# The last attention's positional queries and turned tiles, reordered and made narrower

## The chip, the core and the metric

The kernel runs on one core of a Trainium2 chip. The metric is the device time of one execution in microseconds (us), the median of several runs. TensorE multiplies matrices, VectorE and ScalarE (ACT) do element-wise work, GpSimd (POOL) does some of it too, and SyncE (SP) issues the transfers.

## The reference

Two blocks of two layers each are computed for 512 latent tokens and 256 context tokens of width 1024. The change concerns the last mixer alone, an attention with 16 heads over a compressed key and value ("mla"):

```python
q = (_rmsnorm(q_a, qa_norm) @ w_qb).reshape(B, L, MLA_HEADS, MLA_NOPE_DIM + MLA_ROPE_DIM)
q_nope, q_pe = q[..., :128], q[..., 128:]          # 128 and 64 wide
q_pe = _apply_rope(q_pe, cos, sin)                  # halves x1, x2: x1 cos - x2 sin, x1 sin + x2 cos
s = q_nope . k_nope + q_pe . k_pe                   # 512 queries x 768 keys
p = softmax(s * MLA_SCALE);  o = p @ v;  y = (o * silu(z)) @ w_out
```

## The kernel before, in words

All engines run one program each and hand over by semaphores. The function `mla` of each engine (TensorE from line 1225, ScalarE from 1875, VectorE from 2528) holds this attention. After a set-up a loop goes over the heads: `step(h, e, follow)` finishes head h and, where `follow` is set, prepares head n = h + 1. There are 16 steps, and the last has no follower. `e` is the parity of the head and picks one of two sets of buffers `MP[e]`.

Products that need more than the fast format's precision are made in three products each, of a high part (the value rounded to `fp32r`) and a low part (what the rounding left). ScalarE usually writes the high part, VectorE the low one, and helpers `three` (line 1247), `gate` (1290) and `scores` (1315) issue the three products. GpSimd makes the two parts of the gate's weight tile (`split_gates`, lines 532 and 534), two instructions of 128x1024, as soon as the tile has landed in `ringA`. SyncE loads a tile when the reading product of its predecessor has counted `readA` up (`load_A`, line 401): that product is the last of `gate`.

The scores of a head are 512 queries by 768 keys: four tiles u of 128 queries. PSUM has eight banks; banks 0 and 1 hold one tile's scores, banks 2 and 3 another's, banks 4 and 5 the turned (transposed) tile, bank 6 whatever product is small (queries, rotation, latent product, output), bank 7 the gate of the next head.

In one step TensorE issues, in this order: the gate's groups 0 to 3 of the next head, its folded weights (`fold_keys`, 1264), the scores of tiles 2 and 3, the next head's positional queries, turn 0 (six transposes, line 1334), gate group 4, the latent queries, turn 1, gate group 5, the rotation (line 1278), turn 2, gate groups 6 and 7, turn 3, the latent product (36 products of 256 columns, line 1247), the next head's scores of tiles 0 and 1 (12 products on line 1247 and 12 on 1315), the output (1321).

The positional queries of a head are 64 wide. Their product has them twice, in rows 0 to 63 and again in rows 64 to 127, because the positional part of the scores runs two query tiles side by side on the two halves of TensorE's rows (line 1314). ScalarE copies the product to `qp`; `rotate` multiplies its first 64 rows by a constant matrix `rot64` with entries 1 and -1, which swaps the halves of the 64 with their sign; VectorE's `rope_q` (2565; helper `rope`, lines 2227 and 2228) forms `qp * cos + rotated * sin` over 128 rows and 512 queries; ScalarE's `rotated` (1904) writes the high part, VectorE's `positional_low` (2574) the low one. The scores wait for the last of these (`ml_qpl`).

Each tile u goes: maxima (VectorE, 2579), exponential (ScalarE, 1915), normalise (VectorE, 2590 and 2592), turn u (TensorE, 1334), copy as high part (ScalarE, 1924), low part (VectorE, 2599). As one pair of banks takes all turned tiles, turn u + 1 waits until the low part of tile u has been read:

```python
if u > 0:
    pe.wait_ge(sem("ml_pl"), (h * 4 + u) * 2 + half - 1)
```

VectorE's order in a step is: normalise 0, the low weights, normalise 1, maxima 2 and 3, low 0, normalise 2, the queries' low part (2563), normalise 3, low 1, `rope_q`, low 2, `positional_low`, low 3, the next head's maxima 0 and 1, the output's product (2624). ScalarE's is: weights, the positional copy (1896), copy 0, exponential 2, the latent queries' copy (1900), exponential 3, copies 1 and 2, `rotated`, copy 3, the gate's Silu (1908), the latent product's copy (1943), the next head's exponentials 0 and 1.

Of the kernel before, what the change touches and what calls it, by code (L numbers as in the profile page):

```python
# [14 lines left out]
P = 128  # L15
# [9 lines left out]
HEAD = 64  # L25
# [64 lines left out]
def build(nc, streamA, streamB, streamC, x_in, ctx2_in, smalls_in, consts_in, lvl_in, sgu_in, out):  # L90
    with ExitStack() as ctx:
# [87 lines left out]
        def mla_read(h, k):  # L179
            return RA + START_A["mla"] + h * 2 + k + 1  # L180

        def turned(half):

            return ps[:, 4 + half, 0:3 * P].rearrange("p (n t) -> p n t", t=P)

        def gate_high(e):

# [55 lines left out]
        def odd_roped(hp):  # L243
# [10 lines left out]
        tk = carve()  # L254
        M = dict(og=tk(HEADS, LAT), qa=tk(2, LAT), qah=tk(2, LAT), kva=tk(T), kvah=tk(T), kpe=tk(T), kpeh=tk(T),
                 kvT=tk(NT, P), kvTh=tk(NT, P), p=tk(2, T), pT=tk(NT, LAT))
        MP = [dict(qp=tk(LAT), qph=tk(LAT), q=tk(LAT), qh=tk(LAT), z=tk(LAT), wv=tk(P)) for _ in range(2)]
        rb, rb_r = (v.rearrange("p s n -> p (s n)") for v in (ringB[:], ringB_r[:]))
        ML = dict(pT=rb_r[:, 0:3072].rearrange("p (a b) -> p a b", b=LAT), wc=rb_r[:, 3072:3328], wch=rb_r[:, 3328:3584],
                  wp=rb_r[:, 3584:3840], wph=rb_r[:, 3840:4096])  # L260
# [303 lines left out]
        def _(pe):  # L564
# [664 lines left out]
            def mla():  # L1229
# [43 lines left out]
                    pe.wait_ge(sem("ml_qp"), h + 1)  # L1273
                    queries(ML["wch"], ML["wc"]).then_inc(sem("ml_q_done"), 1)

                def rotate(h, e):
                    pe.wait_ge(sem("ml_ql"), h + 1)
                    nc.tensor.matmul(ps[:, 6, :], C("rot64")[0:HEAD, :], MP[e]["qp"][0:HEAD, :], start=True, stop=True) \
                        .then_inc(sem("ml_rot"), 1)

                def gate(h, e, lo, hi):
                    if lo == 0:
                        pe.wait_ge(sem("splitA"), gate_split(h))
# [14 lines left out]
                def scores(h, e, at):  # L1298
                    B = MP[e]
                    if at == 0:  # L1300
                        pe.wait_ge(sem("ml_qpl"), h + 1)
                    else:
                        pe.wait_ge(sem("ml_exp"), h * 4 + 2)
                    for j in range(2):
                        u = slice((at + j) * P, (at + j + 1) * P)
                        for t0, tn, half in pieces(T):
                            t = slice(t0, t0 + tn)
                            three(ps[:, 2 * j + half, 0:tn], rounded(B["qh"][:, u]), rounded(B["q"][:, u]),
                                  rounded(M["kvah"][:, t]), rounded(M["kva"][:, t]), True, False)
                    for t0, tn, half in pieces(T):  # L1310
                        t = slice(t0, t0 + tn)
                        for i, (q, k) in enumerate((("qph", "kpeh"), ("qph", "kpe"), ("qp", "kpeh"))):
                            for j in range(2):
                                r, u = slice(j * HEAD, (j + 1) * HEAD), slice((at + j) * P, (at + j + 1) * P)
                                mm = nc.tensor.matmul(ps[:, 2 * j + half, 0:tn], rounded(B[q][r, u]), rounded(M[k][r, t]),  # L1315
                                                      start=False, stop=i == 2, skip_group_check=True)
                    mm.then_inc(sem("ml_sc"), 2)
# [5 lines left out]
                def step(h, e, follow):  # L1323

                    n = h + 1

                    def turn(u):
                        pe.wait_ge(sem("ml_p"), h * 4 + u + 1)
                        for half in range(2):
                            if u > 0:  # L1330
                                pe.wait_ge(sem("ml_pl"), (h * 4 + u) * 2 + half - 1)
                            for c in range(3):
                                at = (3 * half + c) * P
                                mm = nc.tensor.transpose(turned(half)[:, c, :], M["p"][:, u % 2, at:at + P], ident)  # L1334
                            mm.then_inc(sem("ml_tr"), 1)

                    if follow:
                        gate(n, 1 - e, 0, 4)
                        fold_keys(n, 1 - e)
                    scores(h, e, 2)  # L1340
                    if follow:
                        positional(n)
                    turn(0)
                    if follow:
                        gate(n, 1 - e, 4, 5)
                        latent_queries(n)
                    turn(1)
                    if follow:
                        gate(n, 1 - e, 5, 6)
                        rotate(n, 1 - e)  # L1350
                    turn(2)
                    if follow:
                        gate(n, 1 - e, 6, 8)
                    turn(3)
                    if follow:
                        pe.wait_ge(sem("ml_rope"), n + 1)
                    else:
                        pe.wait_ge(sem("ml_free"), n)
                    for half in range(2):
                        pe.wait_ge(sem("ml_pl"), (h * 4 + 2 * half + 2) * 2)  # L1360
                        u = slice(half * CTX, (half + 1) * CTX)
                        for c in range(NT):
                            mm = three(ps[:, 6, u], rounded(M["kvTh"][:, c, :]), rounded(M["kvT"][:, c, :]),
                                       rounded(M["pT"][:, c, u]), ML["pT"][:, c, u], c == 0, c == NT - 1)
                    mm.then_inc(sem("ml_oc_done"), 1)
                    if follow:
                        scores(n, 1 - e, 0)
                    output(h, e)
# [13 lines left out]
                positional(0)  # L1382
                gate(0, 0, 7, 8)
                latent_queries(0)
                rotate(0, 0)
                pe.wait_ge(sem("ml_set_dve"), 6)
                scores(0, 0, 0)
                with pe.Fori(0, HEADS // 2 - 1) as g:
# [48 lines left out]
        def _(act):  # L1437
# [432 lines left out]
            def mla():  # L1870
# [22 lines left out]

                def positional(h, e):
                    act.wait_ge(readA, mla_read(h, 0))
                    nc.scalar.activation(MP[e]["qp"], ps[:, 6, :], ACT.Copy).then_inc(sem("ml_qp"), 1)

                def latent_queries(h, e):
                    act.wait_ge(sem("ml_q_done"), h + 1)
# [18 lines left out]
                def step(h, e, follow):  # L1918
                    n = h + 1

                    def copy_p(u):
                        for half in range(2):
                            act.wait_ge(sem("ml_tr"), (h * 4 + u) * 2 + half + 1)
                            nc.scalar.activation(rounded(M["pT"][:, 3 * half:3 * half + 3, u * P:(u + 1) * P]), turned(half), ACT.Copy) \
                                .then_inc(sem("ml_pt"), 1)

                    if follow:
                        weights(n, 1 - e)
                        positional(n, 1 - e)
                    copy_p(0)  # L1930
                    exps(h, 2)
                    if follow:
                        latent_queries(n, 1 - e)
                    exps(h, 3)
                    copy_p(1)
                    copy_p(2)
                    if follow:
                        rotated(n, 1 - e)
                    copy_p(3)
                    if follow:  # L1940
                        gate(n, 1 - e)
                    act.wait_ge(sem("ml_oc_done"), h + 1)
                    nc.scalar.activation(M["oc"], ps[:, 6, :], ACT.Copy).then_inc(sem("ml_oc"), 1)
                    if follow:
                        exps(n, 0)
                        exps(n, 1)
# [57 lines left out]
        def _(dve):  # L2004
# [524 lines left out]
            def mla():  # L2529
# [33 lines left out]
                    TT(rounded(MP[e]["q"]), ps[:, 6, :], plain(rounded(MP[e]["qh"])), ALU.subtract).then_inc(sem("ml_ql"), 1)  # L2563

                def rope_q(h, e):
                    q = MP[e]["qp"]
                    dve.wait_ge(sem("ml_rot"), h + 1)
                    rope(q, ps[:, 6, :], M["tmp"], cos, sin)
                    dve.drain()
                    TT(q, q, M["tmp"], ALU.add).then_inc(sem("ml_rope"), 1)  # L2570

                def positional_low(h, e):
                    dve.wait_ge(sem("ml_qph"), h + 1)
# [9 lines left out]
                def step(g, e, follow):  # L2583
# [10 lines left out]
                    def low(u):  # L2594
                        at = slice(u * P, (u + 1) * P)
                        for half in range(2):
                            n = slice(3 * half, 3 * half + 3)
                            dve.wait_ge(sem("ml_pt"), (h * 4 + u) * 2 + half + 1)
                            TT(ML["pT"][:, n, at], turned(half), plain(rounded(M["pT"][:, n, at])), ALU.subtract) \
                                .then_inc(sem("ml_pl"), 1)  # L2600

                    normalise(0)
# [4 lines left out]
                    maxima(h, 3)  # L2607
                    low(0)
                    normalise(2)
                    if follow:  # L2610
                        queries_low(n, 1 - e)
                    normalise(3)
                    low(1)
                    if follow:
                        rope_q(n, 1 - e)
                    low(2)
                    if follow:
                        positional_low(n, 1 - e)
                    low(3)
                    if follow:  # L2620
                        maxima(n, 0)
                        maxima(n, 1)
                    dve.wait_ge(sem("ml_o"), h + 1)
# [70 lines left out]
def make_consts(np):  # L2694
# [13 lines left out]
    put("rot128", rot)  # L2708
    rot = np.zeros((HEAD, P), np.float32)
    for m in range(HEAD):  # L2710
        if m < 32:
            rot[m + 32, [m, m + HEAD]] = -1
        else:
            rot[m - 32, [m, m + HEAD]] = 1
    put("rot64", rot)
    inv = np.float32(10000.0) ** (-np.arange(16, dtype=np.float32) / np.float32(16))
    t = np.arange(LAT)
# [5 lines left out]
    d = np.arange(P) % 32  # L2723
    ang = pos[d // 16] * inv[d % 16][:, None]
    put("cos64", np.cos(ang))
    put("sin64", np.sin(ang))
    q, k = np.arange(P)[:, None], np.arange(P)[None, :]
    put("maskl", np.where(k >= q, 0, NEG).astype(np.float32))
    put("maskr", np.where(k <= q, 0, NEG).astype(np.float32))
# [145 lines left out]
```

## Time and profile before

| what | us |
|---|---|
| median of three runs | 3581.41 |
| the three runs | 3583.78, 3581.41, 3579.53 |
| span of the profiled execution | 3582.1 |
| TensorE busy (products) | 3336.1 |
| VectorE, ScalarE, GpSimd busy | 1896.3, 1170.7, 1094.1 |

The profile is of one execution, and gives its span, from the first to the last instruction; no other time is given for that execution, and its span lies within the three runs. In the rows below a time with many digits, such as 3267.54, is in us from the start of the span; the number behind it is the duration. A start is recorded when an engine begins an instruction, and this includes waiting for a port; the time that an engine spent waiting for a semaphore before it stands in brackets, with what released it. Products overlap in TensorE, so that their durations add up to more than their spacing.

### The profile page before, as it was taken

The page shows a single profiled execution, that of the slowest core. Times are in us where ns is not written, and L with a number is a line of the kernel's source. Part 1 is how long each engine was busy: PE and PEld are TensorE (multiplying, and loading weights), DVE is VectorE, ACT ScalarE, POOL GpSimd, SP SyncE. Part 2 cuts the span into 40 slices and gives each one's busy share as a digit, 9 for nine tenths or more (in the row PEclk, how much of TensorE's full clock was granted, in tenths as well). Part 3 has the DMA queues.
Part 4 walks back from the last instruction along what each step waited for, and adds up shares of the span by engine and source line. Part 5 has one row for each costly group of instructions (what it writes and reads, how often), then busy time and mean ns, then how long its engine had stood idle before and what let it go on. Part 6 is the DMA issues. An engine that isn't in the chain of part 4 may idle for free.

```text
span 3582.1 us, 54335 instructions
## 1 busy us (share of the span) xinstructions
PE 3336.1 (93%) x21476; PEld 2761.1 (77%) x21476; DVE 1896.3 (53%) x2932; ACT 1170.7 (33%) x1886; POOL 1094.1 (31%) x716
## 2 busy tenths in 40 slices
PE   6998999999998878999999999999996997999988
PEld 4776788888886656777788888888885786777766
DVE  4454510002336664025757878787878343665656
ACT  3443211111224431111343433434342222555532
POOL 3331735455634045668600000000000541111135
PEclk8998999999999989999999999999997987999989
DMA  6222223233210024544311111111112111111112
GB/s 253 83 82 106 106 94 135 100 135 123 78 62 33 7 89 159 188 158 160 112 59 51 46 57 46 57 42 42 48 36 95 47 62 45 40 43 35 35 61 81
DMA packets 83008, 294.70 MB, mean 82 GB/s; under 512 B 8208, under 2 KB 10256, under 8 KB 81936
## 3 DMA queue, kind: packets, MB, share of 16 engines
q1 hardware_dynamic: 76096, 274.30, 21.9%
q10 hardware_dynamic: 6736, 17.83, 1.3%
q8 instruction: 138, 2.26, 0.3%
q14 instruction: 38, 0.31, 0.0%
HBM read 275.32 MB, written 16.78 MB: 82 GB/s over the span
## 4 chain that ended last, share of the span: by engine, by line
PE 76%; DVE 14%; DVEq 4%; ACT 3%; issue 2%; DMA 1%; SPq 0%; ACTq 0%
PE ps L579 32%; PE ps L712 17%; PE ps L1247 5%; DVE arena L2431 2%; PE ps L688 2%; DVEq L2422 2%; DVE rstd L2437 2%; DVE arena L2427 2%; DVE arena L2421 2%; PE ps L1290 2%; PE ps L951 1%; DVE arena L2418 1%; PE ps L1315 1%; PE ps L1171 1%; PE ps L1334 1%
## 5 line engine op out<-in xcount | busy, mean ns | idle before, releaser
L509 POOL TENSOR_TENSOR ringB_r<-ringA,consts 128x1024 fp32r<-128x1024 f32 (+1 forms) x260 | 410.8, 1589 | 1858.5 <-PE ps L1171 1019.4
L579 PE MATMUL ps<-x_r,ringB_r 128*128 128x512 f32 (+1 forms) x2616 | 732.9, 350 | 14.9 <-DVE a_r L2013 14.9
L579 PE MATMUL ps<-x_r,ringA_r 128*128 128x512 f32 (+1 forms) x2616 | 739.9, 352 | 3.4 <-DVE rstd L2437 2.5
L512 POOL TENSOR_TENSOR ringA_r<-ringA,ringB_r 128x1024 fp32r<-128x1024 f32 (+1 forms) x260 | 507.9, 1963 | 28.5
L579 PEld LDWEIGHTS ps<-x_r,ringB_r 128*128 128x128 f32 x2616 | 415.6, 189 | 91.2 <-issue 25.1
L579 PEld LDWEIGHTS ps<-x_r,ringA_r 128*128 128x128 f32 x2616 | 414.3, 189 | 74.1 <-DVE rstd L2437 6.0
L579 PE MATMUL ps<-a_r,ringA_r 128*128 128x512 f32 x1472 | 377.5, 337 | 0.0
L712 PE MATMUL ps<-a_r,ringB_r 128*128 128x512 f32 (+1 forms) x1440 | 358.8, 357 | 17.0 <-DVE a_r L2125 10.9
L2201 DVE TENSOR_TENSOR arena<-arena,ps 128x768 f32 (+1 forms) x44 | 36.1, 821 | 585.1 <-PE ps L579 372.3
L579 PE MATMUL ps<-a_r,ringB_r 128*128 128x512 f32 (+1 forms) x1144 | 345.0, 356 | 0.0
L712 PEld LDWEIGHTS ps<-a_r,ringB_r 128*128 128x128 f32 x1440 | 237.2, 189 | 61.7 <-DVE a_r L2125 16.6
L2125 DVE TENSOR_TENSOR a_r<-arena,a_r 128x768 fp32r<-128x768 f32 (+1 forms) x120 | 178.6, 1528 | 179.8 <-ACT a_r L1571 179.8
L579 PEld LDWEIGHTS ps<-a_r,ringA_r 128*128 128x128 f32 x1472 | 224.5, 188 | 33.0
L712 PE MATMUL ps<-a_r,ringA_r 128*128 128x512 f32 x720 | 217.5, 356 | 0.0
L579 PEld LDWEIGHTS ps<-a_r,ringB_r 128*128 128x128 f32 x1144 | 189.6, 190 | 30.3
L712 PE MATMUL ps<-arena_r,ringB_r 128*128 128x512 f32 (+1 forms) x768 | 195.0, 363 | 7.4 <-DVE arena_r L2125 7.3
L1571 ACT ACTIVATE a_r<-arena 128x768 fp32r<-128x768 f32 (+1 forms) x120 | 82.8, 731 | 274.9 <-PE ps L712 274.0
L1247 PE MATMUL ps<-arena_r 128*128 128x256 f32 (+1 forms) x768 | 147.5, 318 | 9.2 <-DVE arena_r L2574 6.5
L712 PEld LDWEIGHTS ps<-arena_r,ringB_r 128*128 128x128 f32 x768 | 128.7, 191 | 32.9 <-issue 8.5
L2125 DVE TENSOR_TENSOR arena_r<-arena,arena_r 128x768 fp32r<-128x768 f32 (+1 forms) x64 | 89.5, 1427 | 107.0 <-ACT arena_r L1571 107.0
L532 POOL TENSOR_TENSOR x_r<-ringA,consts 128x1024 fp32r<-128x1024 f32 x16 | 30.9, 1928 | 376.6 <-DMA ringA<-streamA 376.6
L1247 PEld LDWEIGHTS ps<-arena_r 128*128 128x128 f32 x768 | 122.9, 193 | 20.1 <-issue 7.3
(359 smaller groups left out, 5602.4 us busy)
## 6 DMA issues: line engine op xcount, KB each, us to landing
ringA<-streamA SPq DMA_DIRECT2D x232, 512.0 KB, 3.5
arena<-streamC SPq DMA_DIRECT2D x136, 512.0 KB, 6.8
ringB<-streamB SPq DMA_DIRECT2D x100, 512.0 KB, 3.5
x_scratch<-x ACTq DMA_DIRECT2D x8, 1024.0 KB, 6.6
x<-x_in SPq DMA_DIRECT2D x2, 3072.0 KB, 11.9
x<-x_scratch SPq DMA_DIRECT2D x3, 2048.0 KB, 8.7
a<-streamC SPq DMA_DIRECT2D x8, 512.0 KB, 12.5
x_scratch<-x ACTq DMA_DIRECT2D x2, 1536.0 KB, 7.4
```

Source lines behind the costliest of these rows:

```text
L509: nc.gpsimd.tensor_tensor(high_r[:, high_slot, t], ring[:, slot, t], ones[:, 0:1].broadcast_to([P, n]), ALU.mult)
L512: last = nc.gpsimd.tensor_tensor(ring_r[:, slot, t], ring[:, slot, t], high_r[:, high_slot, t].bitcast(F32), ALU.subtract)
L579: mm = nc.tensor.matmul(ps[:, bank + half, 0:tn], wk, src[:, k, t], start=k == 0 and i == 0, stop=k == DC - 1 and i == 2)
L688: mm = nc.tensor.matmul(ps[32 * j:32 * j + 32, b, at:at + 256], spad[:, vec, 2 * t + k, :], ring[:, t, k, r * 256:(r + 1) * 256], start=t ...
L712: mm = nc.tensor.matmul(ps[:, 2 * n + half, 0:tn], w, src[:, t], start=k == 0 and i == 0, stop=k == nk - 1 and i == 2)
L1247: mm = nc.tensor.matmul(out, w, src, start=start and i == 0, stop=stop and i == 2, skip_group_check=True)
L1290: mm = nc.tensor.matmul(ps[:, 7, :], w, src[:, k, 0:LAT], start=k == 0 and i == 0, stop=k == DC - 1 and i == 2)
L1571: nc.scalar.activation(out_ring(name, p, chunk.shape[-1])[0], chunk, ACT.Copy).then_inc(sem("out_high"), 1)
L2125: TT(low, chunk, high.bitcast(F32), ALU.subtract).then_inc(sem("out_low"), 1)
L2421: TT(halves(H["ql"][:, p, :], h), halves(B["q"], h), P_queries, ALU.mult).then_inc(sem("hg_lvl"), 1)
L2422: dve.drain()
L2427: TT(S_keys, S_keys, both_ways(P_, 0, T + 2 * h - 1, h, True), ALU.mult)
```

## The change

The positional weights' second copy is laid out turned by 32 places, so that one product has the plain queries in rows 0 to 63 and the swapped ones in rows 64 to 127; the sign moves into the `sin64` constant. The rotation product goes. The product is copied to a new buffer `qr`. `qp` and `qph` get 256 columns: rows 0 to 63 hold query tiles 0 and 2, rows 64 to 127 tiles 1 and 3, so that `rope_q` is four operations of 64x256 and a sum of 128x256. Turned tiles 2 and 3 go to banks 0, 1 and 2, 3, where scores have been read by their exponential, and their turns wait no more for a low part. In the orders, exponential 3 comes before the latent queries' copy, normalise 3 before the queries' low part, and the rope with its high and low part comes behind all turned tiles.

```diff
-        def turned(half):
+        def turned(u, half):
-            return ps[:, 4 + half, 0:3 * P].rearrange("p (n t) -> p n t", t=P)
+            bank = 4 + half if u < 2 else 2 * (u - 2) + half
+            return ps[:, bank, 0:3 * P].rearrange("p (n t) -> p n t", t=P)
+
+        def row_half(v, i):
+            return v.rearrange("p (u i t) -> p u i t", i=2, t=P)[:, :, i, :]
...
-        MP = [dict(qp=tk(LAT), qph=tk(LAT), q=tk(LAT), qh=tk(LAT), z=tk(LAT), wv=tk(P)) for _ in range(2)]
+        MP = [dict(qr=tk(LAT), qp=tk(LAT // 2), qph=tk(LAT // 2), q=tk(LAT), qh=tk(LAT), z=tk(LAT), wv=tk(P)) for _ in range(2)]
...
-                def rotate(h, e):
-                    pe.wait_ge(sem("ml_ql"), h + 1)
-                    nc.tensor.matmul(ps[:, 6, :], C("rot64")[0:HEAD, :], MP[e]["qp"][0:HEAD, :], start=True, stop=True) \
-                        .then_inc(sem("ml_rot"), 1)
...
-                                r, u = slice(j * HEAD, (j + 1) * HEAD), slice((at + j) * P, (at + j + 1) * P)
+                                r, u = slice(j * HEAD, (j + 1) * HEAD), slice(at // 2 * P, (at // 2 + 1) * P)
...
-                            if u > 0:
-                                pe.wait_ge(sem("ml_pl"), (h * 4 + u) * 2 + half - 1)
+                            if u == 1:
+                                pe.wait_ge(sem("ml_pl"), h * 8 + half + 1)
...
-                        gate(n, 1 - e, 5, 6)
-                        rotate(n, 1 - e)
+                        gate(n, 1 - e, 5, 7)
                     turn(2)
                     if follow:
-                        gate(n, 1 - e, 6, 8)
+                        gate(n, 1 - e, 7, 8)
                     turn(3)
                     if follow:
-                        pe.wait_ge(sem("ml_rope"), n + 1)
+                        pe.wait_ge(sem("ml_ql"), n + 1)
...
                     exps(h, 2)
+                    exps(h, 3)
                     if follow:
                         latent_queries(n, 1 - e)
-                    exps(h, 3)
                     copy_p(1)
                     copy_p(2)
+                    copy_p(3)
                     if follow:
                         rotated(n, 1 - e)
-                    copy_p(3)
-                    if follow:
                         gate(n, 1 - e)
...
                 def rope_q(h, e):
-                    q = MP[e]["qp"]
-                    dve.wait_ge(sem("ml_rot"), h + 1)
-                    rope(q, ps[:, 6, :], M["tmp"], cos, sin)
+                    q, tmp = (v.rearrange("p (u t) -> p u t", t=P) for v in (MP[e]["qp"], M["tmp"][:, 0:LAT // 2]))
+                    plain_rows, turned_rows = slice(0, HEAD), slice(HEAD, P)
+                    dve.wait_ge(sem("ml_qp"), h + 1)
+                    for i, rows in enumerate((plain_rows, turned_rows)):
+                        TT(q[rows], row_half(MP[e]["qr"], i)[plain_rows], row_half(cos, i)[plain_rows], ALU.mult)
+                        TT(tmp[rows], row_half(MP[e]["qr"], i)[turned_rows], row_half(sin, i)[turned_rows], ALU.mult)
                     dve.drain()
-                    TT(q, q, M["tmp"], ALU.add).then_inc(sem("ml_rope"), 1)
+                    TT(MP[e]["qp"], MP[e]["qp"], M["tmp"][:, 0:LAT // 2], ALU.add).then_inc(sem("ml_rope"), 1)
...
                     normalise(2)
+                    normalise(3)
                     if follow:
                         queries_low(n, 1 - e)
-                    normalise(3)
                     low(1)
+                    low(2)
+                    low(3)
                     if follow:
                         rope_q(n, 1 - e)
-                    low(2)
-                    if follow:
                         positional_low(n, 1 - e)
-                    low(3)
-                    if follow:
                         maxima(n, 0)
                         maxima(n, 1)
```

## Rows read from the trace of the kernel before

**Rows 1.** Busy time by engine over the loop: PE, PEld, DVE, ACT, POOL, then clock.
```profile
3040.00:3440.00 400.00, 382.55 (x2285) 303.38 (x2283) 237.00 (x479) 206.35 (x390) 55.79 (x26) 1.00 0.12 40
```

**Rows 2.** TensorE in order of time, one step: start, duration, line, tiles, count, wait.
```profile
3266.97 0.82 PE L1334 MATMUL ps<-consts,arena 128*128 128x128 f32 x6
3267.54 0.47 PE L1290 MATMUL ps<-x_r 128*128 128x512 f32 x1
...
3268.55 1.12 PE L1278 MATMUL ps<-arena,consts 64*128 64x512 f32 x2
3270.23 1.01 PE L1334 MATMUL ps<-consts,arena 128*128 128x128 f32 x6 [0.56 <-DVE ringB_r L2599]
3271.00 0.48 PE L1290 MATMUL ps<-x_r 128*128 128x512 f32 x1
...
3272.24 0.40 PE L1290 MATMUL ps<-x_r,ringA_r 128*128 128x512 f32 x1
...
3273.89 0.36 PE L1247 MATMUL ps<-arena_r 128*128 128x256 f32 x1
...
3278.16 2.40 PE L1247 MATMUL ps<-arena_r 128*128 128x256 f32 x13
```

**Rows 3.** ScalarE in order of time, the same step.
```profile
3259.96 0.41 ACT L1892 ACTIVATE ringB_r<-ringA 128x256 fp32r<-128x256 f32 x1
...
3267.82 0.90 ACT L1915 ACTIVATE arena<-ps,st 128x768 f32<-128x768 f32 x1
...
3268.72 0.86 ACT L1924 ACTIVATE arena_r<-ps 128x384 fp32r<-128x384 f32 x2
```

**Rows 4.** VectorE in order of time, the same step.
```profile
3269.62 1.02 DVE L2599 TENSOR_TENSOR ringB_r<-ps,arena_r 128x384 fp32r<-128x384 f32 x2
3270.55 0.68 DVE L2227 TENSOR_TENSOR ringB<-ps,consts 128x512 f32<-128x512 f32 x1
3271.15 0.68 DVE L2228 TENSOR_TENSOR arena<-arena,consts 128x512 f32<-128x512 f32 x1
```

**Rows 5.** VectorE earlier in that step, an operation of 256 columns.
```profile
3260.75 0.42 DVE L2559 TENSOR_TENSOR ringB_r<-ringA,ringB_r 128x256 fp32r<-128x256 f32 x1
3261.08 0.16 DVE L2590 RECIPROCAL st<-st 128x1 f32<-128x1 f32 x1
```

**Rows 6.** The set-up in order of time, VectorE and GpSimd.
```profile
3031.12 2.44 POOL L532 TENSOR_TENSOR x_r<-ringA,consts 128x1024 fp32r<-128x1024 f32 x1 [25.73 <-DMA ringA<-streamA]
3031.13 0.68 DVE L2228 TENSOR_TENSOR arena<-arena,consts 128x512 f32<-128x512 f32 x1
3031.89 2.22 DVE L2570 TENSOR_TENSOR arena<-arena,ringB 128x512 f32<-128x512 f32 x1
3033.70 2.61 POOL L534 TENSOR_TENSOR ringA_r<-ringA,x_r 128x1024 fp32r<-128x1024 f32 x1
...
3034.81 2.06 DVE L2574 TENSOR_TENSOR arena_r<-arena,arena_r 128x512 fp32r<-128x512 f32 x1 [0.70 <-ACT arena_r L1904]
```

**Rows 7.** A last gate product and GpSimd's instructions, in order of time, two steps.
```profile
3192.70 0.40 PE L1290 MATMUL ps<-x_r,ringA_r 128*128 128x512 f32 x1
...
3196.71 1.89 POOL L532 TENSOR_TENSOR x_r<-ringA,consts 128x1024 fp32r<-128x1024 f32 x1 [21.93 <-DMA ringA<-streamA]
...
3276.43 1.89 POOL L532 TENSOR_TENSOR x_r<-ringA,consts 128x1024 fp32r<-128x1024 f32 x1 [22.16 <-DMA ringA<-streamA]
3278.47 2.39 POOL L534 TENSOR_TENSOR ringA_r<-ringA,x_r 128x1024 fp32r<-128x1024 f32 x1
```

**Rows 8.** Busy time and clock, as rows 1: scores in loop, last step and set-up.
```profile
3259.20:3262.72 3.52, 3.52 (x27) 2.86 (x25) 1.45 (x4) 0.89 (x3) 0.00 (x0) 1.00 0.00 0
3444.66:3449.74 5.08, 5.08 (x25) 4.03 (x25) 0.98 (x3) 0.00 (x0) 0.00 (x0) 0.66 0.03 12
3037.01:3043.23 6.22, 6.22 (x25) 4.99 (x25) 0.00 (x0) 0.97 (x1) 0.00 (x0) 0.52 0.00 0
```

**Rows 9.** All runs of line 532: duration min, median, max, first and last start.
```profile
L532 POOL TENSOR_TENSOR x_r<-ringA,consts x16: 1892/1894/2443, 2996.7 to 3382.6; 128x1024 fp32r<-128x1024 f32 x16
```

More of the change, by code:

```diff
@@ L1329, in turn @@
                         for half in range(2):
-                            if u > 0:
-                                pe.wait_ge(sem("ml_pl"), (h * 4 + u) * 2 + half - 1)
+                            if u == 1:
+                                pe.wait_ge(sem("ml_pl"), h * 8 + half + 1)
                             for c in range(3):
                                 at = (3 * half + c) * P
-                                mm = nc.tensor.transpose(turned(half)[:, c, :], M["p"][:, u % 2, at:at + P], ident)
+                                mm = nc.tensor.transpose(turned(u, half)[:, c, :], M["p"][:, u % 2, at:at + P], ident)
                             mm.then_inc(sem("ml_tr"), 1)
@@ L1384, in mla @@
                 latent_queries(0)
-                rotate(0, 0)
                 pe.wait_ge(sem("ml_set_dve"), 6)
@@ L1895, in positional @@
                     act.wait_ge(readA, mla_read(h, 0))
-                    nc.scalar.activation(MP[e]["qp"], ps[:, 6, :], ACT.Copy).then_inc(sem("ml_qp"), 1)
+                    nc.scalar.activation(MP[e]["qr"], ps[:, 6, :], ACT.Copy).then_inc(sem("ml_qp"), 1)
                 def latent_queries(h, e):
@@ L1923, in copy_p @@
                             act.wait_ge(sem("ml_tr"), (h * 4 + u) * 2 + half + 1)
-                            nc.scalar.activation(rounded(M["pT"][:, 3 * half:3 * half + 3, u * P:(u + 1) * P]), turned(half), ACT.Copy) \
+                            nc.scalar.activation(rounded(M["pT"][:, 3 * half:3 * half + 3, u * P:(u + 1) * P]), turned(u, half), ACT.Copy) \
                                 .then_inc(sem("ml_pt"), 1)
@@ L2598, in low @@
                             dve.wait_ge(sem("ml_pt"), (h * 4 + u) * 2 + half + 1)
-                            TT(ML["pT"][:, n, at], turned(half), plain(rounded(M["pT"][:, n, at])), ALU.subtract) \
+                            TT(ML["pT"][:, n, at], turned(u, half), plain(rounded(M["pT"][:, n, at])), ALU.subtract) \
                                 .then_inc(sem("ml_pl"), 1)
@@ L2710, in make_consts @@
     for m in range(HEAD):
[L2711 to L2714, printed above, removed]
+        rot[(m + 32) % HEAD, [m, m + HEAD]] = 1
     put("rot64", rot)
@@ L2725, in make_consts @@
     put("cos64", np.cos(ang))
-    put("sin64", np.sin(ang))
+    put("sin64", np.where(np.arange(P)[:, None] % HEAD < 32, -np.sin(ang), np.sin(ang)))
     q, k = np.arange(P)[:, None], np.arange(P)[None, :]
@@ L2817 @@
         wb[:, :, k * P:(k + 1) * P] = qb[k, :, :, 0:P].transpose(1, 2, 0)
-        for at in (0, HEAD):
-            wb[:, :, 640 + k * P + at:640 + k * P + at + HEAD] = qb[k, :, :, P:].transpose(1, 0, 2)
+        for at, places in ((0, np.arange(HEAD)), (HEAD, (np.arange(HEAD) + 32) % HEAD)):
+            wb[:, :, 640 + k * P + at:640 + k * P + at + HEAD] = qb[k, :, :, P:][:, :, places].transpose(1, 0, 2)
     wb[:, :, 384:512] = kvb[:, :, 0:P].transpose(1, 2, 0)
```

## The prediction

> **What bounds the kernel now.** I read the busy time over the last attention's loop first, then one step of it on each engine in order of time, then GpSimd's rhythm. Over 400 us of the loop TensorE is busy 382.55 us at full granted clock, VectorE 237, ACT 206 and GpSimd 56 [rows 1]. So TensorE sets the pace, and only its own work and the few waits in its order can give time back. A step lasts 26.54 us: four steps lie between GpSimd's line 532 at 3276.43 and its last run at 3382.6, and it runs once a step [rows 7, 9].
>
> **What the change takes away.** Rows 2 are the stretch that it rewrites. Gate group 5 starts at 3267.54, the rotation (two passes, 1.12 us) at 3268.55, turn 2 at 3270.23 after 0.56 us of waiting for VectorE's low part, the latent product at 3273.89: 6.35 us. New order: groups 5 and 6 take 1.47 (six gate products start within 1.24 us, 3271.00 to 3272.24, and the last holds TensorE 0.23), so turn 2 starts at 3269.01. It writes score banks that the exponential has read, and its tile was normalised before. A turn takes 0.57 (3266.97 to 3267.54), and the third product of a group starts 0.54 after the first (1.24 less three spacings). So group 7's last product starts at 3270.13, turn 3 at 3270.37, and TensorE is free at 3270.94.
>
> **The queues that it reorders.** ACT: exponential 3 now comes before the latent queries' copy, but cannot start before turn 1 has ended (3267.79), and so stays at 3267.82; the copy takes the place of the first turned tile's at 3268.72 and ends at 3269.32 [rows 3]. VectorE: the queries' low part starts where tile 1's low part starts now, 3269.62 [rows 4], and holds the queue 0.60, as line 2227 does. Six low parts follow at 0.465 each (two take 0.93, 3269.62 to 3270.55); tile 1's second half starts at 3270.69, takes 0.55 and ends at 3271.24. There the product can start. So TensorE waits 0.3 us, and the stretch is 3.76 us against 6.35: **2.6 us less**. The product lasts 4.39 us as now (3273.89 to 0.12 behind the start of its last product, 3278.16), and ends at 3275.69.
>
> **What is now late.** The next scores need both parts of the positional queries. These used to be ready under the product; now the rope starts behind the last low part, at 3270.22 + 6 x 0.465 = 3273.01. A 256-wide tensor-tensor takes 0.42, and 0.33 from start to start [rows 5]; half-height ones have no row, and I price them alike. Four: 3273.01, .34, .68 and 3274.01, the last done at 3274.43. A drain costs 0.08 (3031.81 to 3031.89, rows 6), so the sum runs from 3274.51 to 3274.93. ACT's copy takes 0.41 [rows 3], the low part 0.42, each hand-over some 0.05: done at 3275.85, scores at 3275.93. Undisturbed, the scores start 2.35 us before the 3278.28 of now, and a step is 2.35 us shorter.
>
> **The collision.** The rope's five operations and the positional low part now read two tensors from SBUF. The set-up of this stage shows what GpSimd does to such operations [rows 6]: one, 512 wide, of a size that takes 0.68 alone [rows 4], took 2.22 behind GpSimd's line 532, and another 2.06 behind line 534; each ended 0.55 after the GpSimd instruction. Line 532 took 2.44 instead of 1.89 behind the VectorE operation that started with it. One holds the other off for a whole instruction. In the loop this costs nothing now: GpSimd works from 3276.43 to 3280.86 [rows 7], when VectorE is through with this stretch. But GpSimd's start hangs on the last gate product, which frees the tile to be reloaded: 4.01 to 4.19 us from the one's start to the other's (3192.70 to 3196.71, 3272.24 to 3276.43) [rows 2, 7]. That product moves to 3270.13, so GpSimd arrives at 3274.14 to 3274.32, **ahead of the sum at 3274.51**.
>
> Then line 532 gets in behind the fourth rope operation and ends at 3276.16. The sum slips in between the two GpSimd instructions (256 wide: 0.29 behind the first one's end, 0.55 less 256 elements) and ends at 3276.45. Line 534 runs from 3276.30 for 2.39. ACT's copy ends at 3276.90, and the low part behind it waits for line 534 and ends at 3278.98. With hand-over and refill the scores start at 3279.16, **0.88 us later than now**.
>
> TensorE has been idle for 3.4 us by then, and its clock is the next price. In the last step it idles 2.35 us before the scores (from 3442.31, the output's end), and the stretch of 24 score products then took 5.08 us against 3.52 in the loop, at a mean granted clock of 0.66: the 1.2 GHz level for most of it, where the loop has 2.4 [rows 8]. That is 1.56 us. Bounds: nothing (0.56 idle in each step leaves the clock at 1.00, rows 1 and 2), and 2.7 us (the set-up's scores behind a longer idle, 6.22 us at 0.52, rows 8). I take 1.56, the nearest gap.
>
> **The sum.** Line 532 runs 16 times [rows 9]: two before the set-up's third, and thirteen inside steps, one in each of the first thirteen. So of the 15 steps with a follower 13 collide: 13 x (0.88 + 1.56) = +31.7. Two are free: 2 x -2.35 = -4.7. Set-up: without the rotation (1.12) and its hand-over the rope is over when GpSimd arrives at 3031.12; only the low part waits, for line 532 to 3033.0, and scores start at 3033.4 against 3037.01: -3.6. The last step has the same two waits for low parts and no rope: -2.4, by the loop's price. Total +21. The profiled execution has a span of 3582.1 against a median of 3581.4 of the three runs; I forecast **3603 us**.
>
> **Rivals.**
> - *The rope is slower than its size.* Its operations change their first partition from one to the next, which no VectorE row here does. At 0.42 from start to start (no overlap) the fourth starts at 3274.27, most often behind GpSimd's arrival. Then the fourth takes the gap (3276.42), the sum waits for line 534 (3278.95), copy and low part end at 3279.87: scores 1.74 later, idle 4.3 us, the clock's price between 1.56 and 2.7, say 2.1. 13 x 3.84 - 10 = +40: 3622 us.
>  The Trainium skill (VectorE: DVE Perf Modes, section on two Vector instructions with no wait between them) has this as a model: an instruction that starts in another quadrant of partitions than the previous one is held until every earlier one has finished. By that rule the second to fourth operations are held, and the time is 3622; no row here shows it.
> - *GpSimd is late: the other side.* The place is the sum, at 3274.51. If it goes first, only the low part waits, for line 532 that is itself put off: it ends at 3276.95, scores start at 3277.08, 1.2 us earlier than now, after 1.4 us of idle, which I price at no clock. 13 x -1.2 - 10.7 = -26: 3555. It decides from where GpSimd arrives 0.0 to 0.2 us later than I have it. For it: line 2228, recorded 0.01 behind line 532, still went first [rows 6], so GpSimd seems to ask somewhat after its recorded start, and the late steps have 0.2 us to spare. Against: the rope has nothing in hand either.
> - *The lock does not bite these operations* (half the partitions): 15 x -2.35 - 6 = -41: 3540. Against it: sum and low part are full height.
> - *The collision happens but the clock stays.* 13 x 0.88 - 10.7 = +1: 3583. For it: TensorE is dense around the gap. Against: 2.35 us sufficed.
>
> **Chances.** Forecast 0.40, slow rope 0.23, clock stays 0.11, GpSimd late 0.18, no lock 0.08. A difference under 0.2% (7 us) is about what a measurement of this kernel cannot tell from none. Slower: 0.40 + 0.23 = 0.63. Same: 0.11. Faster: 0.26. The range reaches down to where GpSimd is late and up past the slow rope: 3553 to 3626; the lock-free case and the upper clock price in every step stay outside. The slower cases alone span 3594 to 3626.
>
> **What would show it.** Right: in the first thirteen steps TensorE idle for about 3.4 us before the scores, ended by the positional low part; that part recorded at 2 us instead of 0.42 and ending just behind line 534; the sum near 1.9 us; granted clock 0.5 behind the gap; steps near 29 us, and near 24.2 where GpSimd has no work. Slow rope: the fourth rope operation long too. Wrong: a sum of 0.42 in every step and steps of 24 to 25.5 us would mean that GpSimd came late or did not disturb; steps of 27.5 at a clock of 1.00, that only the clock's price fell away. The rotation (line 1278) and turns 2 and 3's waits for low parts should be gone in every case.

## The result, and the profile after

The changed kernel takes 3626.7 us (median of four runs, 3622.9 to 3629.9) against 3582.6 for the kernel before: a ratio of 1.012, 95% interval 1.0109 to 1.0132. It is 44 us slower. The direction and the mechanism were forecast; the size was not: 3603 was said, half of this loss, and 3626.7 lies just above the range.

The profiled execution spans 3621.1 us, 39.0 more than before. It is the shortest of the four runs (3622.9), so this account is of 39 us and not of the whole 44. The loop shows what became of TensorE; this row is the busy time by engine over the same stretch as [rows 1], with the clock third from the end:

```profile
3040.00:3440.00 400.00, 349.58 (x1990) 289.97 (x1989) 250.40 (x449) 172.53 (x345) 56.26 (x26) 0.90 0.11 34
```

TensorE is busy 349.6 of 400 us instead of 382.6, and its mean granted clock is 0.90 instead of 1.00. The waits in the loop, from 3080 to 3480 us (who waited for what, us in total, times, longest), have one new name for TensorE. The low parts' waits on line 1334 are gone, and TensorE now waits for the positional low part (line 2574). This stretch holds twelve of the thirteen steps in which GpSimd has a tile to split, and one without:

```profile
PEld ps L1252 <- DVE arena_r L2574: 48.6, 13, 4.2
PE ps L1252 <- DVE arena_r L2574: 45.9, 13, 4.0
```

One step in order of time, VectorE and GpSimd (GpSimd's lines 532 and 534 are 537 and 539 here; 2567 and 2568 are the rope's products, 2570 its sum, 2574 the positional low part):

```profile
3268.23 0.40 DVE L2567 TENSOR_TENSOR arena<-arena,consts 64x256 f32<-64x256 f32 x1
3268.65 0.42 DVE L2568 TENSOR_TENSOR ringB<-arena,consts 64x256 f32<-64x256 f32 x1
3269.08 0.42 DVE L2567 TENSOR_TENSOR arena<-arena,consts 64x256 f32<-64x256 f32 x1
3269.43 1.90 POOL L537 TENSOR_TENSOR x_r<-ringA,consts 128x1024 fp32r<-128x1024 f32 x1 [26.18 <-DMA ringA<-streamA]
3269.52 2.08 DVE L2568 TENSOR_TENSOR ringB<-arena,consts 64x256 f32<-64x256 f32 x1
3271.46 2.34 POOL L539 TENSOR_TENSOR ringA_r<-ringA,x_r 128x1024 fp32r<-128x1024 f32 x1
3271.68 2.41 DVE L2570 TENSOR_TENSOR arena<-arena,ringB 128x256 f32<-128x256 f32 x1
3274.57 0.42 DVE L2574 TENSOR_TENSOR arena_r<-arena,arena_r 128x256 fp32r<-128x256 f32 x1 [0.48 <-ACT arena_r L1902]
```

The four products start 0.42, 0.43 and 0.44 apart, not 0.33. GpSimd gets in before the fourth, which lasts 2.08 us and ends 0.27 behind line 537. The sum lasts 2.41 and ends 0.29 behind line 539. This is the slow-rope rival's case. Another step shows the forecast's order of events:

```profile
3180.22 0.42 DVE L2568 TENSOR_TENSOR ringB<-arena,consts 64x256 f32<-64x256 f32 x1
3180.23 2.17 POOL L537 TENSOR_TENSOR x_r<-ringA,consts 128x1024 fp32r<-128x1024 f32 x1 [25.81 <-DMA ringA<-streamA]
3180.72 1.96 DVE L2570 TENSOR_TENSOR arena<-arena,ringB 128x256 f32<-128x256 f32 x1
3182.54 2.34 POOL L539 TENSOR_TENSOR ringA_r<-ringA,x_r 128x1024 fp32r<-128x1024 f32 x1
3183.16 2.00 DVE L2574 TENSOR_TENSOR arena_r<-arena,arena_r 128x256 fp32r<-128x256 f32 x1 [0.48 <-ACT arena_r L1902]
```

Here the fourth product starts 0.01 before GpSimd and is free, and GpSimd's line 537 is put off by it (2.17 instead of 1.89); the sum (1.96) and the positional low part (2.00) wait. TensorE's idle time before the scores tells the two apart: 3.44 to 3.49 us in five of the thirteen steps, 3.91 to 4.03 in eight. The end of it on TensorE, a step of either kind (line 1252 issues the scores, 1321 the output behind the 24 of them):

```profile
3185.22 3.70 PE L1252 MATMUL ps<-arena_r 128*128 128x512 f32 x12 [3.49 <-DVE arena_r L2574]
3190.11 1.13 PE L1321 MATMUL ps<-ringB,arena 128*128 128x512 f32 x2
...
3275.04 4.21 PE L1252 MATMUL ps<-arena_r 128*128 128x512 f32 x12 [3.96 <-DVE arena_r L2574]
3280.95 1.13 PE L1321 MATMUL ps<-ringB,arena 128*128 128x512 f32 x2
```

The 24 score products take 4.9 to 6.3 us, 5.7 in the mean of the thirteen steps, instead of 3.5. In the second of the two the mean granted clock is 0.55, so most of the stretch ran at the lower level (1.2 GHz):

```profile
3275.04:3280.95 5.91, 5.91 (x24) 4.73 (x24) 0.00 (x0) 3.16 (x4) 0.00 (x0) 0.55 0.00 0
```

In the two steps where GpSimd has no tile to split, TensorE idles 0.38 and 0.32 us, and the scores of the last of them start 24.66 us after those of the one before.

### The profile page after: what moved, and what is told of

It reads as the page before. It is cut to its first block, busy times and chain, and to the rows that moved or that the text cites. A ratio compares the mean times of both kernels' runs of the same rounds, so it can differ in the third digit from the quotient of the medians.

```text
span 3621.1 us, 54285 instructions
## 1 busy us (share of the span) xinstructions
PE 3345.7 (92%) x21444; PEld 2782.5 (77%) x21444; DVE 1928.5 (53%) x2964; ACT 1159.8 (32%) x1886; POOL 1091.3 (30%) x716
## 4 chain that ended last, share of the span: by engine, by line
PE 72%; DVE 18%; DVEq 5%; ACT 3%; issue 2%; DMA 1%; SPq 0%; ACTq 0%
PE ps L584 31%; PE ps L717 17%; PE ps L1252 4%; DVE arena L2428 3%; DVE arena L2424 2%; DVEq L2419 2%; PE ps L693 2%; DVE rstd L2434 2%; DVE arena L2418 2%; PE ps L1290 2%; DVE arena L2415 1%; PE ps L1315 1%; PE ps L956 1%; PE ps L1176 1%; PE ps L1166 1%
## 5 line engine op out<-in xcount | busy, mean ns | idle before, releaser
L1252 PE MATMUL ps<-arena_r 128*128 128x256 f32 (+1 forms) x768 | 173.3, 356 | 62.0 <-DVE arena_r L2574 57.8
L1252 PEld LDWEIGHTS ps<-arena_r 128*128 128x128 f32 x768 | 140.7, 218 | 82.6 <-DVE arena_r L2574 52.7
```

The costliest lines, as they stand in the source:

```text
L1252: mm = nc.tensor.matmul(out, w, src, start=start and i == 0, stop=stop and i == 2, skip_group_check=True)
```

## The experiments

All runs stand beside runs of the kernel before on the same chip, whose median was 3582.3 for the first four and 3583.9 for the last four. Differences to the changed kernel are between chips whose kernels before agree within 1.6 us.

**e1: the rope's four products with one first partition.** It leaves out the swap between the halves of the rows, so that the positional queries are not the real ones.

```diff
-                    for i, rows in enumerate((plain_rows, turned_rows)):
-                        TT(q[rows], row_half(MP[e]["qr"], i)[plain_rows], row_half(cos, i)[plain_rows], ALU.mult)
-                        TT(tmp[rows], row_half(MP[e]["qr"], i)[turned_rows], row_half(sin, i)[turned_rows], ALU.mult)
+                    for i in range(2):
+                        to_q, to_tmp = (q, tmp) if i == 0 else (sq[:, k, 0:LAT // 2].rearrange("p (u t) -> p u t", t=P) for k in range(2))
+                        r = slice(0, P if i == 0 else HEAD)
+                        TT(to_q[r], row_half(MP[e]["qr"], i)[r], row_half(cos, i)[r], ALU.mult)
+                        TT(to_tmp[r], row_half(MP[e]["qr"], i)[r], row_half(sin, i)[r], ALU.mult)
```

> The changed kernel with the rope's four products all starting at partition 0: the first two 128 rows high, the last two 64 rows high, into scratch (so the lower half of the rope is not right: it leaves out the swap between the two halves of rows). Theory A (an operation whose first partition differs from the one before it gets no overlap): starts 0.33 us apart for all four, also the 64-high ones, so the fourth is ahead of GpSimd and lasts 0.4; only the sum waits for GpSimd's first instruction, and the positional low part (2 us) for its second. Scores about 0.5 to 0.9 us earlier per colliding step than in the changed kernel, in all 3610 to 3620 us. Theory B (64-high operations are slow by themselves): starts of third and fourth 0.42 apart, the fourth 2.1 us long, 3627 us as the changed kernel.

Measured: 3595.0 us (3591.1 to 3608.1, seven runs), ratio 1.0044 (1.0031 to 1.0058). VectorE and GpSimd in order of time, one step (here 2569 and 2570 are the products, 2572 the sum, 2576 the low part):

```profile
3282.16 0.42 DVE L2569 TENSOR_TENSOR arena<-arena,consts 128x256 f32<-128x256 f32 x1
3282.49 0.42 DVE L2570 TENSOR_TENSOR ringB<-arena,consts 128x256 f32<-128x256 f32 x1
3282.83 0.41 DVE L2569 TENSOR_TENSOR sq<-arena,consts 64x256 f32<-64x256 f32 x1
3283.16 0.41 DVE L2570 TENSOR_TENSOR sq<-arena,consts 64x256 f32<-64x256 f32 x1
3283.44 1.90 POOL L537 TENSOR_TENSOR x_r<-ringA,consts 128x1024 fp32r<-128x1024 f32 x1 [24.55 <-DMA ringA<-streamA]
3283.65 1.97 DVE L2572 TENSOR_TENSOR arena<-arena,ringB 128x256 f32<-128x256 f32 x1
3286.10 2.00 DVE L2576 TENSOR_TENSOR arena_r<-arena,arena_r 128x256 fp32r<-128x256 f32 x1 [0.48 <-ACT arena_r L1902]
```

Starts 0.33 apart, the 64-high ones too. So theory A holds and B is out: the height is innocent, the change of the first partition costs 0.1 us each time. In all thirteen steps GpSimd comes ahead of the sum and behind the fourth product, exactly the collision that the forecast drew, and TensorE idles 3.14 to 3.21 us.

The time missed its expectation: it was 15 to 25 us lower, mostly because the clock fell in only eight of the thirteen steps of the profiled execution. That execution is the fastest of seven runs (3591.1 to 3608.1); whether the slower ones had more falls no trace shows. Two steps on TensorE, scores and output:

```profile
3117.61 2.37 PE L1252 MATMUL ps<-arena_r 128*128 128x512 f32 x12 [3.21 <-DVE arena_r L2576]
3121.15 1.12 PE L1321 MATMUL ps<-ringB,arena 128*128 128x512 f32 x2
...
3145.02 2.98 PE L1252 MATMUL ps<-arena_r 128*128 128x512 f32 x12 [3.20 <-DVE arena_r L2576]
3150.08 1.13 PE L1321 MATMUL ps<-ringB,arena 128*128 128x512 f32 x2
```

The same idle time is followed by 3.54 us for the 24 products in one step and by 5.06 in the other, at mean granted clocks of 1.00 and 0.66. Steps of the first kind last 27.4 us from output to output (3178.98 to 3206.41), 0.9 more than the 26.54 of before, which is the forecast's 0.88; those of the second kind 28.9. One of the eight steps with a fall is longer still, with 6.2 us for its products.

**e2: GpSimd kept out of the rope's way.** Its two instructions wait for the positional low part of the step in which the tile lands. The helper that does this is called for the first two tiles ahead of the loop, without the wait (not shown).

```diff
...
+                    if not isinstance(h, int):
+                        pool.wait_ge(sem("ml_qpl"), h - 1)
...
```

> The changed kernel, where GpSimd splits a gate tile only after the positional low part of the step is done (one more wait on ml_qpl), so that it can't collide with the rope; nothing else is altered. Theory lock (the whole loss is the collision and the clock behind it): the fourth product and the sum last 0.42 us, TensorE idles 0.3 to 0.6 us before the scores, granted clock 1.00 in the loop, a step is 24.2 to 24.7 us, and the time 3582.6 - 15 x 2.0 - 6, about 3547 us (3540 to 3555). Rival (the rope behind all low parts is simply too late, GpSimd is a bystander): TensorE keeps over 2 us of idle before the scores and the time stays above 3590 us.

Measured: 3545.4 us, ratio 0.9893 (0.9876 to 0.9909), 81 us below the changed kernel for one wait on an engine that is mostly idle. One step in order of time:

```profile
3282.10 0.42 DVE L2575 TENSOR_TENSOR ringB<-arena,consts 64x256 f32<-64x256 f32 x1
3282.59 0.43 DVE L2577 TENSOR_TENSOR arena<-arena,ringB 128x256 f32<-128x256 f32 x1
...
3283.51 0.43 DVE L2581 TENSOR_TENSOR arena_r<-arena,arena_r 128x256 fp32r<-128x256 f32 x1 [0.49 <-ACT arena_r L1909]
...
3283.99 2.36 PE L1259 MATMUL ps<-arena_r 128*128 128x512 f32 x12 [0.38 <-DVE arena_r L2581]
3284.01 1.90 POOL L538 TENSOR_TENSOR x_r<-ringA,consts 128x1024 fp32r<-128x1024 f32 x1 [20.12 <-DVE arena_r L2581]
```

The fourth product is back at 0.42, sum and low part at 0.43, the idle time before the scores at 0.38 (0.27 to 0.39 in the 15 steps), and a step lasts 24.6 us (3259.39 to 3283.99). So the whole loss is the collision and what follows it; the rope's late place by itself costs TensorE 0.3 to 0.4 us a step.

**e3: the rope earlier instead.** ScalarE's high part moves forward with it, and TensorE gets one wait for the last low part ahead of the scores, for the banks' sake (not shown).

```diff
                     normalise(2)
+                    if follow:
+                        rope_q(n, 1 - e)
                     normalise(3)
                     if follow:
                         queries_low(n, 1 - e)
                     low(1)
+                    if follow:
+                        positional_low(n, 1 - e)
                     low(2)
                     low(3)
-                    if follow:
-                        rope_q(n, 1 - e)
-                        positional_low(n, 1 - e)
```

> The changed kernel with VectorE's rope between normalise 2 and normalise 3 instead of behind the last low part, ScalarE's high part behind copy 1 and VectorE's positional low part behind low 1; GpSimd as it was. Theory lock and place: rope ends before GpSimd arrives, no operation of it is over 0.45 us in the loop, scores follow the product without a wait, a step is 24.3 to 24.8 us, time 3582.6 - 15 x 1.9 - 2 for the last step = about 3552 us (3545 to 3560); the set-up keeps its collision. Rival (the rope's 2.2 us on VectorE delay normalise 3, the low parts and the product by as much as they save): 3570 us or more, with TensorE waiting before turn 3 or the product.

Measured: 3551.3 us, ratio 0.9914 (0.9897 to 0.9931). The steps last 24.8 us, and none of the rope's operations on VectorE in the loop is longer than 0.43. The scores follow at once; a little of the wait has moved to the product, which now begins 0.65 late:

```profile
3280.29 0.39 PE L1252 MATMUL ps<-arena_r 128*128 128x256 f32 x1 [0.65 <-DVE ringB_r L2601]
```

**e4: TensorE kept busy through the gap.** The collision stays.

```diff
                     if follow:
+                        for _ in range(14):
+                            nc.tensor.matmul(ps[:, 4, :], rounded(M["kvTh"][:, 0, :]), rounded(M["pT"][:, 0, :]), start=True,
+                                             stop=True, skip_group_check=True)
                         scores(n, 1 - e, 0)
```

> The changed kernel with 14 products of 512 columns that nobody reads, issued by TensorE between the latent product and the wait for the positional low part (3.2 us at full clock), in each of the 15 steps with a follower. Theory clock (idle lowers the granted clock, which costs 2.27 us of the 24 score products per colliding step): clock 1.00 through the loop, the 24 score products 3.5 us, 13 x -2.27 + 2 x 2.9 for the two steps without a collision = -24, about 3603 us. Rival (the scores are slow for another reason, such as the collision itself): clock may stay but the time is the changed kernel's or up to 6 us more, 3627 to 3633 us.

Measured: 3601.2 us, ratio 1.005 (1.0034 to 1.0067): 25.5 us less than the changed kernel, for 210 products more. One step on TensorE:

```profile
3263.46 3.40 PE L1367 MATMUL ps<-arena_r 128*128 128x512 f32 x14
3267.60 2.36 PE L1252 MATMUL ps<-arena_r 128*128 128x512 f32 x12 [0.75 <-DVE arena_r L2577]
...
3271.14 1.12 PE L1321 MATMUL ps<-ringB,arena 128*128 128x512 f32 x2
```

The collision is there in all thirteen steps. The scores still wait for the low part, but take 3.54 us again. So the clock's share is separate from the wait's. The two steps without a collision grew by about 2.7 us each (27.2 and 27.4 from output to output), so the thirteen others gave (25.5 + 5.4) / 13 = 2.4 us each, near the 2.2 that their score products had shown.

**e5: only the banks, in the kernel before.** `turned(u, half)` and the turns' waits of the change, all else as before; one wait for the last low part is added ahead of the scores, for the banks' sake.

> The kernel before with one part of the change: turned tiles 2 and 3 in the score banks and their turns without the wait for a low part; rotation, full-width rope and all orders as before. Theory (the parts are good by themselves, the loss comes from the rope's new place): turn 2 follows the rotation at once, the product then waits for the rope at about 3272.7 instead of starting at 3273.9, 1.0 to 1.2 us less in each of 15 steps and 2.4 in the last, about 3564 us (3558 to 3570), clock 1.00. GpSimd arrives 1.4 us earlier but finds no operation with two SBUF inputs. Rival (freeing the banks alone already leads into the collision or moves the wait to the rope in full): 3578 us or more.

Measured: 3568.9 us, ratio 0.9958 (0.9941 to 0.9975). The product waits only 0.21 for the rope, as foreseen:

```profile
3271.34 0.38 PE L1248 MATMUL ps<-arena_r 128*128 128x256 f32 x1 [0.21 <-DVE arena L2572]
```

**e6: only the single product and the half-width rope.** The changed kernel with the banks, turns' waits and orders of before.

> The changed kernel with the banks, the turns' waits and all orders of the kernel before: only the single product and the half-width rope remain, at the old place behind low 1. Theory: the rope takes 2.2 us of VectorE there instead of 2.0, turn 3 waits for low 2 as before or 0.2 us longer, the rotation's 1.1 us on TensorE turn into waiting; nothing collides, since the positional low part is done about 1.5 us before GpSimd arrives: 3580 to 3587 us, no change. Rival (the four short operations are the loss wherever they stand): 3595 us or more.

Measured: 3583.9 us (ten runs), ratio 1.0001 (0.9992 to 1.0011). The rotation's 1.1 us came back as longer waits of turns 2 and 3, 1.06 and 1.35 against 0.56 and 0.49 before:

```profile
3275.17 1.01 PE L1334 MATMUL ps<-consts,arena 128*128 128x128 f32 x6 [1.06 <-DVE ringB_r L2600]
...
3278.22 1.01 PE L1334 MATMUL ps<-consts,arena 128*128 128x128 f32 x6 [1.35 <-DVE ringB_r L2600]
```

Between them the two parts are worth 15 us and nothing. Neither makes the loss: it is in the order that the change puts on top, and of this order in the rope's place, since e3 moves the rope alone and is rid of it.

**e7 and e8: the set-up's order too.** Both add this, e7 to e3 and e8 to e2 (ScalarE and a wait of TensorE to match):

```diff
                 weights_low(0, 0)
-                queries_low(0, 0)
                 rope_q(0, 0)
                 positional_low(0, 0)
+                queries_low(0, 0)
```

> The early rope of the third run, and in the set-up too the rope, its high and its low part ahead of the latent queries' parts. Theory: the set-up's rope ends before GpSimd arrives, its scores start about 6 us earlier than there; 3551 - 6 = about 3545 us (3541 to 3549). Rival (the set-up's scores wait for something else, such as the keys' parts): 3549 to 3553 us.

> The second run (GpSimd waits for the positional low part) with the set-up's order of the one before this. Theory: steps of 24.6 us as there, and the set-up's scores about 5 us earlier: 3545 - 5 = about 3540 us (3536 to 3544), the lowest of all. Rival (the set-up gains nothing): 3543 to 3547 us.

Measured: e7 3543.2 us, ratio 0.9888 (0.9871 to 0.9904); e8 3541.1 us, ratio 0.9878 (0.9861 to 0.9894). In e7's set-up the rope's low part is done 2.6 us before GpSimd arrives, and TensorE waits 1.5 us for the scores where it waited 8.1 in the changed kernel. The scores then take 3.5 us at full clock (in e3, behind 7.7 us of idle, TensorE was at the lower level):

```profile
3025.41 0.43 DVE L2577 TENSOR_TENSOR arena_r<-arena,arena_r 128x256 fp32r<-128x256 f32 x1 [0.48 <-ACT arena_r L1904]
...
3026.69 2.34 PE L1252 MATMUL ps<-arena_r 128*128 128x512 f32 x12 [1.54 <-DVE arena_r L2563]
...
3028.44 1.89 POOL L537 TENSOR_TENSOR x_r<-ringA,consts 128x1024 fp32r<-128x1024 f32 x1 [24.34 <-DMA ringA<-streamA]
```

e7 is 8 us below e3; e8 only 4 below e2, and these two medians are too close for their spread. Both e7 and e8 beat both kernels, by 41 to 43 us and by 84 to 86 us. Which of the two is better is open: their intervals overlap. e8 was expected to be the lowest of all, which these runs can't show.

## Why the prediction was right and wrong, point by point

**The stretch to the product: right.** Without GpSimd in the way a step lasts 24.6 us (e2), where the working gave 26.54 - 2.35 = 24.2. The product waited for low 1, and the scores for the positional low part.

**GpSimd's arrival: right.** The last gate product of the step shown starts at 3265.35 and line 537 at 3269.43, 4.08 us later, inside the 4.01 to 4.19 of [rows 2, 7]; over the thirteen steps it is 3.98 to 4.27. It did come forward into the rope, and each caught operation ended 0.27 to 0.30 us behind GpSimd's instruction, as the forecast had worked out for 256 columns (0.29) from the set-up's rows [rows 6].

**The step that failed first: "a 256-wide tensor-tensor takes 0.42, and 0.33 from start to start; half-height ones have no row, and I price them alike".** They start 0.42 to 0.44 apart, so the fourth product starts 0.3 us later than reckoned. What this does depends on GpSimd's delay. In eight steps it is 3.98 to 4.08 us, GpSimd comes ahead of the fourth product, and fourth product and sum both wait: that is the rival's case, with its 0.23, and it costs 1.7 us against the 26.54 of before, without the clock's share. In the other five it is 4.16 to 4.27, the fourth product goes first and puts line 537 off (2.08 to 2.18 us instead of 1.89): the forecast's order, but 0.3 us later, at 1.2 and not 0.88. e1 shows the cause: with one first partition the spacing is 0.33 again, the forecast's order holds in every step, and the wait costs 0.9. By the rule that the prediction quoted from the Trainium skill (VectorE: DVE Perf Modes, two Vector instructions with no wait between them) it should have been so, and this case's rows agree: 0.43 where the first partition changes, 0.33 where it doesn't. The written price should have been the rule's, since nothing in the trace spoke against it.

**The second: the clock, sized at 1.56 us.** It was 2.2 (5.7 less 3.5; by e4 2.4). The row taken, the last step of before behind 2.35 us of idle, was one draw out of several: the last step has this same idle time in all ten kernels traced here, and its scores then take 5.05 to 5.10 us in six of them but 3.54 to 3.56, with no fall, in e2, e4, e5 and e6. In the changed kernel's thirteen steps the price has two sizes, 1.3 to 1.5 us in four and 2.3 to 2.7 in nine, and the length of the idle time does not tell which: 3.44 us is followed by 4.88 in one step and by 6.28 in another. What decides it these runs leave open.

**The third: the set-up, -3.6.** It gained 0.5. From the queries' low part to the scores the set-up takes 7.45 us (3029.01 to 3036.46) instead of 8.40 (3028.61 to 3037.01). There too GpSimd got in ahead of the fourth product, which lasts 2.02; with one first partition (e1) TensorE waits 5.39 us for these scores instead of 8.11. So this is the first failure once more.

**The sum again.** From the set-up's scores to those of the last head is 443.7 us (3036.46 to 3480.13) against 400.7 before (3037.01 to about 3437.7): +43.0. The set-up gives -0.5 and the rest, with the last step, -3.4 (forecast -2.4): +39.0, the difference of the spans. Of the 43.0, the two free steps are about -3.8 (24.6 against 26.54 each), so thirteen collisions are +46.8, or 3.6 each. Step by step they are 3.7: 2.2 of clock and 1.5 of waiting ((5 x 1.2 + 8 x 1.7) / 13 = 1.5); most of the rest is 0.8 us that the first step gained by itself (9.21 us from the set-up's scores to the next ones, instead of 10.03). The forecast had 2.44. So of the 18 us that it lacks of the 39, about 8 are the spacing, about 8 the clock and 3 the set-up, less 1 to 2 from small terms.

**The rivals.** The slow rope's 3622 was near, in part by luck: it took all thirteen steps for its case where eight were, kept nearly the whole gain of the set-up, and had the clock at 2.1. GpSimd late and no lock did not happen in any of the thirteen, and in none did the clock stay. The range ended at 3626 because the upper clock price in every step was left out of it; nine of thirteen steps had about that price.

## What to carry to other kernels

When a change moves a transfer's trigger, follow it to the engine that works on what has landed: here the last gate product came 2.1 us forward and GpSimd with it, into operations that it holds off. Look for VectorE operations with two SBUF inputs within reach of GpSimd's instructions: all that were held off here are such, while the maxima, which read PSUM alone, take 0.96 us whether they start inside a GpSimd instruction, as thirteen do, or outside (e2). Give the idle engine a wait rather than the busy one a collision (one wait was worth 81 us). A few short operations that alternate between the two halves of the partitions do not overlap: price them at their full duration. Count an idle time on TensorE as the wait plus what the clock takes back, and give that second part a range: in these runs 0 to 1.5 us behind 2.35 us of idle, 0 to 2.7 behind 3.2, and 1.3 to 2.7 behind 3.4 to 4.0.

## What the runs showed of the hardware that was not expected

- The outcome of a race between GpSimd and VectorE hangs on a few hundredths of a microsecond. A VectorE operation recorded 0.01 us before GpSimd's went first (3180.22 and 3180.23), and in [rows 6] one 0.01 behind still went first; one recorded 0.09 behind lost (3269.52 and 3269.43), and in e4 one 0.04 behind. That is why equal steps of one loop differ by half a microsecond.

```profile
3064.50 1.90 POOL L537 TENSOR_TENSOR x_r<-ringA,consts 128x1024 fp32r<-128x1024 f32 x1 [24.91 <-DMA ringA<-streamA]
3064.54 2.15 DVE L2571 TENSOR_TENSOR ringB<-arena,consts 64x256 f32<-64x256 f32 x1
```

- In every collision of the loop one waiting VectorE operation, and no second, got into the gap between the two GpSimd instructions, though the gap is only 0.13 us wide (3271.33 to 3271.46), and the second GpSimd instruction is not recorded longer for it when that operation is 256 wide (2.34 against 2.39 alone).
- Equal idle times on TensorE are followed by a fall of its clock in some steps and by none in others: at 3.2 us in eight of thirteen (e1), at 2.35 us, in the last step, in six of ten kernels. The last step's scores in e2 and in e3:

```profile
3414.03 2.36 PE L1259 MATMUL ps<-arena_r 128*128 128x512 f32 x12 [2.35 <-ACT arena L1920]
```

```profile
3415.56 3.92 PE L1252 MATMUL ps<-arena_r 128*128 128x512 f32 x12 [2.35 <-ACT arena L1914]
```
